# Attention sinks as the bias of the logarithm on ScalarE instead of matmuls into the denominator

### What is the reference?

```python
def sink_softmax(logits, sinks):
    s = jnp.broadcast_to(sinks.astype(jnp.float32).reshape(N_KV_HEADS, GROUP, 1, 1),
                         logits.shape[:-1] + (1,))
    p = jax.nn.softmax(jnp.concatenate([logits, s], axis=-1), axis=-1)
    return p[..., :-1]          # the sink takes weight and has no value

    # in swa_prompt, by blocks of 128 queries (16 heads, 2 key heads, head size 64):
    p = sink_softmax(logits, sinks)
    o = jnp.einsum('nbkgqs,nbskd->nbqkgd', p.astype(vb.dtype), vb)
    y = o.reshape(N, S, D_MODEL) @ w_o
```

### Which lines change?

The two matmuls that add the exponential of the sinks to the denominators (L613 for the prompt, L641 for the sample) go, with their operands ESEL and ESR and what VectorE did to fill those. The sinks come from the host on all 128 partitions, in the order of the heads in bank 5, and ScalarE takes their exponential once. The logarithm of the denominators becomes four instructions of 128 columns in a prompt unit (eight of 64 columns in the sample unit), one for each head, with the head's exponential as the bias column: ln(x + bias). Only the last of them signals.

```diff
     def values(n):
             for kb in range(2):
                 for p in range(2):
                     rows = slice(64 * p, 64 * p + 64)
-                    e.matmul(ps[rows, 5, 0:512], lhsT=ONESM[:, :] if i + kb == 1 else ONES[:, 0:64],
-                             rhs=PB[:, n % 2, kb, p, :], start=kb == 0, stop=False)
-            for p in range(2):
-                rows = slice(64 * p, 64 * p + 64)
-                h0 = 8 * g + 4 * p
-                mm = e.matmul(ps[rows, 5, 0:512], lhsT=ESEL[:, :],
-                              rhs=ESR[:, h0:h0 + 4].unsqueeze(2).to_broadcast([128, 4, 128]), start=False, stop=True)
+                    mm = e.matmul(ps[rows, 5, 0:512], lhsT=ONESM[:, :] if i + kb == 1 else ONES[:, 0:64],
+                                  rhs=PB[:, n % 2, kb, p, :], start=kb == 0, stop=kb == 1)
             mm.then_inc(*done("values", n))
...
     # scalar_program
             elif what == "values":
                 n, = a
                 act.wait_ge(*at("values", n))
+                act.wait_ge(*at("exp_sink"))
                 if n:
                     act.wait_ge(*at("attn", n - 1))
-                e.activation(out=REC[:, :], in_=ps[:, 5, 0:512], func=AF.Ln).then_inc(*done("den_ln", n))
+                heads, first = (8, 8) if n == SAMPLE else (4, 4 * UNITS[n][1])
+                wide = 512 // heads
+                for h in range(heads):
+                    cols = slice(wide * h, wide * h + wide)
+                    ln = e.activation(out=REC[:, cols], in_=ps[:, 5, cols], func=AF.Ln, bias=ESN[:, first + h:first + h + 1])
+                ln.then_inc(*done("den_ln", n))
                 act.wait_ge(*at("den_ln", n))
                 e.activation(out=REC[:, :], in_=REC[:, :], func=AF.Exp, scale=-1.0).then_inc(*done("den_exp", n))
...
     # vector_program, constants: ESEL, ESR and their four copies go
-                e.memset(ESEL[:, :], 0.0).then_inc(*done("esel", 0))
-                dve.wait_ge(*at("esel", 0))
-                e.memset(ESEL[0:1, :], 1.0).then_inc(*done("esel", 1))
...
     # sync_program
-                                        (RELT[:, :], rel[:, :]), (SNK[0:1, :], sinks[:, :]))):
+                                        (RELT[:, :], rel[:, :]), (SNK[:, :], sinks[:, :]))):
```

More of the change, by code:

```diff
@@ L256, in build_once @@
     cwd = dram_in("cwd", [128, 24])
-    sinks = dram_in("sinks", [1, 16])
+    sinks = dram_in("sinks", [128, 16])
     rel = dram_in("rel", [128, 16])
@@ L316, in build_once @@
     ONESM = cmk("ONESM", [64], BF16)
-    ESEL = cmk("ESEL", [64], BF16)
-    ESR = cmk("ESR", [16], BF16)
     CM = cmk("CM", [1], F32)
@@ L552, in tensor_program @@
         pe.wait_ge(*at("va_first"))
-        pe.wait_ge(*at("esr"))
+        pe.wait_ge(*at("ones_first"))
         def scores(n):
@@ L636, in sample_values @@
                     rows = slice(64 * g, 64 * g + 64)
[L637 to L642, removed]
+                    mm = e.matmul(ps[rows, 5, 0:512], lhsT=ONES[:, 0:64], rhs=PB[:, n % 2, part, g, :],
+                                  start=part == 0, stop=part == 1)
             mm.then_inc(*done("values", n))
@@ L745, in scalar_program @@
                 act.wait_ge(*at("const", 4))
-                e.activation(out=ESN[0:1, :], in_=SNK[0:1, :], func=AF.Exp).then_inc(*done("exp_sink"))
+                e.activation(out=ESN[:, :], in_=SNK[:, :], func=AF.Exp).then_inc(*done("exp_sink"))
             elif what == "unit":
@@ L946, in vector_program @@
                                 op0=ALU.mult).then_inc(*done("ones_first"))
[L947 to L952, removed]
             elif what == "prep":
@@ L1206, in make_in_maps @@
     rel[32] = -30000.0
-    sinks = f(inputs['sinks']).reshape(1, 16)
+    snk = f(inputs['sinks']).reshape(2, 4, 2)
+    sinks = np.empty((128, 16), np.float32)
+    for half in range(2):
+        sinks[64 * half:64 * half + 64, 0:8] = snk[:, :, half].reshape(1, 8)
+        sinks[64 * half:64 * half + 64, 8:16] = snk[half].T.reshape(1, 8)
     onehot = np.zeros((128, 384), np.float32)
```

### What did one profiled run look like?

One profiled execution on the slowest core, in us unless ns is written; L12 is line 12 of the kernel. 1 busy time (PEld: TensorE's weight loads), 2 busy tenths in 40 slices (PEclk: granted clock), 3 DMA queues, 4 the chain that ended last, 5 costly groups with the idle time before them and its releaser, 6 DMA issues.

```text
span 1533.3 us, 23182 instructions; the slowest of 8 cores (1527.9 to 1533.3 us)
## 1 busy us (share of the span) xinstructions
PE 1464.1 (95%) x8210; PEld 759.1 (50%) x8210; DVE 657.8 (43%) x1153; ACT 432.8 (28%) x771; POOL 148.0 (10%) x277
## 2 busy tenths in 40 slices
PE   4899999989999999999998999978999999999997
PEld 1445554545555555555555444444555555555553
DVE  2765556722242224222386466753224222422257
ACT  3523323421101110111242677752110111011143
POOL 1010000110000000000001222220000000000000
PEclk9999999999999999999998999999999999999998
DMA  9334612561222222222103978863222222321224
GB/s 209 92 63 83 110 28 28 53 86 26 37 42 33 35 31 41 35 34 36 28 14 61 143 121 133 127 100 55 40 36 43 34 35 37 42 42 29 41 63 178
DMA packets 64287, 95.97 MB, mean 63 GB/s; under 512 B 17298, under 2 KB 34194, under 8 KB 64146
## 3 DMA queue, kind: packets, MB, share of 16 engines
q0 software_dynamic: 47744, 70.96, 32.0%
q1 hardware_dynamic: 16434, 23.54, 5.4%
HBM read 153.16 MB, written 14.30 MB: 109 GB/s over the span
## 4 chain that ended last, share of the span: by engine, by line
PE 88%; DVE 4%; issue 3%; DMA 2%; ACT 2%; SPq 1%; POOL 0%; DVEq 0%; ACTq 0%; POOLq 0%
PE ps L467 41%; PE ps L447 23%; PE ps L430 11%; PE ps L541 7%; DMA WR<-wp 2%; DVE H L841 2%; PE ps L603 1%; PE ps L568 1%; PE ps L608 1%; PE ps L405 1%; PE ps L523 1%; DMA X<-xT 1%; DVE YST L841 1%; SPq L1115 1%; PE ps L401 0%
## 5 line engine op out<-in xcount | busy, mean ns | idle before, releaser
L467 PE MATMUL ps<-H,WR 128*128 128x448 bf16 (+1 forms) x3520 | 656.3, 348 | 8.5 <-DVE H L841 7.3
L467 PEld LDWEIGHTS ps<-H,WR 128*128 128x128 bf16 x3520 | 341.1, 97 | 322.7 <-issue 17.8
L447 PE MATMUL ps<-SB,WR 128*128 128x448 bf16 (+1 forms) x2080 | 387.4, 347 | 0.7 <-DMA WR<-wp 0.7
L886 DVE TENSOR_TENSOR SB<-SG,ps 128x448 bf16<-128x448 f32 (+1 forms) x220 | 133.8, 608 | 511.3 <-PE ps L467 509.3
L712 ACT ACTIVATE SG<-ps 128x448 f32<-128x448 f32 (+1 forms) x220 | 117.3, 534 | 723.3 <-PE ps L467 723.3
L447 PEld LDWEIGHTS ps<-SB,WR 128*128 128x128 bf16 x2080 | 200.7, 97 | 184.4 <-issue 1.1
L1104 POOL DMA_DIRECT2D WR<-wp x266 | 140.7, 531 | 1297.3 <-PE ps L467 603.4
L872 DVE TENSOR_TENSOR X<-X,ps 128x448 f32<-128x448 f32 (+1 forms) x280 | 167.2, 609 | 162.3 <-PE ps L447 162.0
L430 PE MATMUL ps<-H,WR 128*128 128x448 bf16 (+1 forms) x960 | 192.6, 355 | 8.8 <-DVE H L841 8.4
L430 PEld LDWEIGHTS ps<-H,WR 128*128 128x128 bf16 x960 | 93.1, 97 | 104.2 <-issue 19.9
L682 ACT ACTIVATE SQ<-X 128x448 bf16<-128x448 f32 (+2 forms) x160 | 84.5, 566 | 125.6 <-DVE X L872 95.1
(11 more groups left out here) (92 smaller groups left out, 510.9 us busy)
## 6 DMA issues: line engine op xcount, KB each, us to landing
WR<-wp POOLq DMA_DIRECT2D x234, 256.0 KB, 5.0
X<-xT SPq DMA_DIRECT2D x8, 896.0 KB, 21.3
WR<-wp POOLq DMA_DIRECT2D x32, 224.0 KB, 4.1
yT<-YST SPq DMA_DIRECT2D x4, 1792.0 KB, 6.3
Bscr<-REP SPq DMA_DIRECT2D x16, 192.0 KB, 1.9
X<-xT SPq DMA_DIRECT2D x8, 225.0 KB, 10.7
yT<-YST SPq DMA_DIRECT2D x4, 320.0 KB, 2.8
TB<-Bscr POOLq DMA_DIRECT2D x2, 512.0 KB, 13.7
```

Source lines behind the costliest of these rows:

```text
L447: mm = e.matmul(ps[:, b, 0:n], lhsT=w[:, k, :], rhs=src[:, k, c0:c1], start=k == 0, stop=k == npl - 1)
L467: mm = e.matmul(ps[:, b, 0:n], lhsT=w[:, k, :], rhs=H[:, k, c0:c1], start=k == 0, stop=k == NCH - 1)
L886: e.tensor_tensor(out=SB[:, jj, c0:c1], in0=SG[:, SG_NO[l, j, ti] % 3, 0:n], in1=ps[:, bank["up", l, j, ti], 0:n], op=ALU.mult).then_inc(* ...
```

### How fast was the old version?

| what | before |
|---|---|
| median of 3 runs | 1533.54 us (1532.62 to 1534.08) |
| profiled execution, its own time | 1534.85 us |
| its span, slowest core (core 0) | 1533.3 us |
| spans of the other cores | 1527.9 to 1530.5 us |
| mean granted TensorE clock, core 0 | 0.986 |
| TensorE matmuls busy | 1464.1 us (95%) |
| VectorE busy | 657.8 us (43%) |
| ScalarE busy | 432.8 us (28%) |
| GpSimd busy | 148.0 us (10%) |

### What was expected?

TensorE was taken as the bound in the attention stage. The terms -7.3 + 2.0 + 1.0 + 0.3 gave -4.0 us, so 1529.5 us, between 1525.5 and 1535.

### Faster or slower?

The kernel needs nearly the same time, 0.33% more.

The changed kernel takes 1539.05 us (median of 7 runs, 1535.78 to 1541.21) against 1533.54 us before: a ratio of 1.0033 with a 95% interval of 1.0023 to 1.0044, slower by about 5 us.

What follows compares the result with a forecast made beforehand.

Steps and rivals of the forecast that it cites:

- The matmuls free 0.22 us of TensorE in a unit: Attention stage: removing the sinks' pair of matmuls from 32 prompt units and the sample unit frees 7.3 us of TensorE time.
- Four logarithms take 1.0 us: ScalarE: a logarithm of 128 columns takes 0.25 us, four about 1.0, so denominators to scaled output grows by 0.4 us.
- 1.0 us of slack hides the longer chain: From product's end to the next unit's values, with two fills between: 1.0 us slack hides the added 0.4 in most units.
- 2.0 us for late squares and narrow fills: Allowance of 2.0 us: late squares delay the sums of the norms, and fills of 256 columns leave less slack.
- 1.0 us for the sample unit: Sample unit: eight logarithms add about 1.0 us, all visible, as TensorE waits 3.4 us for its product.
- 0.3 for the load of the sinks: At the start: the wider load of the sinks costs 0.1 to 0.3 us.
- The way to the other side: If a short logarithm takes 0.4 us, ScalarE is full, units wait for it: about 1543 us; chance of slower 0.13.

### Why the forecast of a gain was wrong

The forecast was 1529.5 us, a gain of 4 us; the kernel became 5 us slower, 1539.05 against 1533.54 us (ratio 1.0033, interval 1.0023 to 1.0044). The main cause: the logarithm in four parts takes 1.14 us where one took 0.60, and the 0.54 us delay the emptying of the two PSUM banks that the fill matmuls share, for which TensorE then waits: 9.2 us in fifteen waits of the slowest core's trace, 3.1 in four before. With the sinks' matmuls out but a single logarithm (one bias column for all heads, so a wrong sink for most) the kernel took 1528.67 us, 0.9975 of before (0.9965 to 0.9986); with the matmuls kept and only the logarithm split it took 1543.97 us, 1.0073 of before (1.0057 to 1.0089). The split costs and the removal gains, each without the other. The 31 steps from unit to unit take 164.46 us with four logarithms and 155.08 with one; with the four kept and only the first bank of three emptied earlier they take 159.13, so the order of that emptying accounts for 5.3 of the 9.4 us between.

- **The matmuls free 0.22 us of TensorE in a unit: right.** Units with two fills went from 4.45 to 4.23 us. With one logarithm the 31 unit steps together fell from 160.45 to 155.08 us.

- **Four logarithms take 1.0 us: too small.** They take 1.14 us, each 0.37 us where 0.25 was forecast; they overlap, so the sum is less than four times that. Two things were left out. An instruction with a bias column takes longer: the logarithm of 512 columns went from 0.60 to 0.69 us when it got one. And the 0.25 us stood for both the length of one and the step to the next. The Trainium skill, on the page "ScalarE: Activation LUTs" (section "What ACT_TABLE_LOAD costs"), gives 186 ns plus 0.833 ns a column with immediate operands, about 93 ns more for a pointer operand, and an overlap of about 93 ns. The traces agree for the pointer operand (90 ns), and an estimate by that page, 387 + 3 x 294 = 1269 ns for the four, is 11% over the 1.14 us measured.

- **1.0 us of slack hides the longer chain: the step that failed.** The slack was measured to the next unit's values, and there it held: in a unit with two fills the product still ends 0.44 us before them. But another instruction waits for the same chain sooner. Every second unit has three fills, the fills share two banks, and the third fill needs the bank of the first. VectorE empties it behind the product, ScalarE behind the reciprocal and the next exponential. In such a unit of before, the cast that empties the bank ended at 865.53 + 0.55 = 866.08 us, and the third fill, the last 8 of 24 matmuls in one run from 863.83, started at 866.44. In after it takes 0.25 us from the cast's end (863.02 + 0.55 = 863.57) to the fill's start (863.82). So the true slack was 866.44 - 866.08 - 0.25 = 0.11 us, and 0.54 us went into it, which leaves a wait of 0.43: that unit takes 5.98 us, with one logarithm 5.53. The eight units with three fills of 384 columns and no sums of norms came to 6.02 us, against 5.54 with one logarithm: TensorE loses 0.48 us on average to have saved 0.22. Emptying that bank ahead of the product and of the next exponential, with the four logarithms as they are, brought those units to 5.55 us and the kernel to 1530.81 us, 0.9993 of before (0.9983 to 1.0004).

- **2.0 us for late squares and narrow fills: too small.** Besides the 19 steps with two or three plain fills, the 12 others, with narrower fills and the pairs and sums of norms, had 65.50 us and went to 69.72, although 12 x 0.22 = 2.6 us of matmuls left them; with one logarithm they take 64.21. The split thus costs 5.5 us there alone. That squares come late for the sums of the norms was forecast, and it shows: the sums waited 2.3 us for the sums of squares in the slowest core's trace of before and 3.9 in that of after. Emptying the bank earlier helped little in the five steps with norms (32.61 us against 32.98), and with one logarithm and 0.68 us of spare work behind the chain on ScalarE they took 32.99, where one logarithm alone took 29.94: there added work on ScalarE costs wherever it stands. Which of the two, work or order, counts for more in these steps stays open.

- **1.0 us for the sample unit, 0.3 for the load of the sinks: not seen.** Eight logarithms of 64 columns took 1.74 us instead of 0.60, but the sample's product was not waiting for them. In before's trace the reciprocal was done at 1020.65 + 0.63 = 1021.28 and the product began at 1024.44, in after's at 1022.56 + 0.63 = 1023.19 and 1025.93: in VectorE's queue it stands behind adds and scalings that go with the fills. TensorE waited 3.40 us for it before; in after it waited 3.2 to 3.3 on four cores, and 2.6 to 2.7 on the four, the slowest among them, where the fills beside it ran longer (24 matmuls of 256 columns in 4.6 us instead of 3.2). The whole stage grew by 4.0 us, as the unit steps did (160.45 to 164.46), so in the medians nothing is left for the sample unit. The first query fill started at 833.75 us before and at 833.85 after (medians over the cores), and at 832.4 to 833.4 in three other kernels with the same load, so no cost of the load is seen above that scatter.

- **The way to the other side was named with the right engine.** It said that ScalarE would be full if a short logarithm took 0.4 us; it takes 0.37 alone and 0.26 in a row, and ScalarE was busy 17.2 of 20 us. But in the plain units of three fills the order of the queue made the wait, as the kernel with the earlier emptying shows. The forecast's chance for slower was too low because the delay was compared with one waiting instruction only.

What stays open: the loss in the five steps with norms, as said, and the last of the 5 us, of which the unit steps explain 4.0. The slowest core of after's timed executions spanned 1534.2 to 1539.7 us, and in five of seven its granted clock was 0.983 or 0.984, where most cores had 0.986 to 0.989; no trace was taken of these. In the execution that was traced, one place is seen: in the fills beside the sample unit, after TensorE had waited 3.83 us, the slowest core's granted clock was 0.64 of full speed from 1020 to 1026 us, a mix of its levels of 1.2 and 2.4 GHz; in before's slowest core it was 0.97 there. Over the executions, all cores together, the mean granted clock was 0.988 in the two kernels that keep the sinks' matmuls (before, beside the experiments, and before with the logarithm split) and 0.986 or 0.987 in the four without them. Whether their removal lowers the clock, and what that costs, wasn't tested.

### What carries over to other kernels?

When a chain gets longer, look for the slack to every instruction that waits for it or stands behind it in an in-order queue, the emptying of a shared bank above all, and not only to the next link of the chain; where units alternate, look at the tighter kind. Splitting one ScalarE instruction has a price: here each further logarithm added 0.15 us (0.69 to 1.14 us for three more), and the bias column 0.09 before that. Weigh it on the latency of the chain before counting what a freer engine gains. An instruction that empties a bank and waits for nothing else is worth trying ahead of the long chain in its queue: that reorder alone brought the kernel from 1.0033 back to 0.9993 of the time before.

### What did the runs show of the hardware that was not expected?

- A bias column costs 90 ns on a logarithm of 512 columns from PSUM (0.597 to 0.687 us). Logarithms with one take 0.37 us for 128 columns and 0.31 for 64; in a row they follow at 0.26 us (four in 1.14 us) and 0.20 us (eight in 1.74 us).
- A wait in the middle of a run of matmuls costs more than the idle time that the profile gives it. The third fill that found its bank late starts at 863.82, 0.28 us after the profile's end of the second fill (860.76 + 2.78 = 863.54). The last matmul of the second fill starts at 863.22; in an unbroken run the matmuls start 0.16 us apart, so the third fill would have started at 863.38, before that end: the true wait is 0.44 us, and the unit took 5.98 us against 5.53 with one logarithm.
